# Layer boundary reordered, the end computed by token halves, the second weight unit split in halves, warm-up matmuls ahead

## The edit

1. Start: the second weight unit is loaded and split in two halves, each with an event of its own, and TensorE waits for the second half only at feature 4. VectorE clears `sq[:, 0]`, and TensorE runs three 512-column f32 matmuls on it ahead of the first unit.
2. Boundary (`post_pre` behind a feed-forward): the first token half of tile 7 is put ahead of the second half of the weight split on ScalarE and ahead of the first on VectorE; the second root, and its reciprocal, come earlier at all four boundaries.
3. End (`final_down`): tiles 6 and 7 of `mlp_down2` are computed by token halves as at the boundaries; sums and transposes of the first 256 tokens stand among the matmuls of the second half, most transposes of the second half stand ahead of and behind its sums; the output has a buffer of its own, `xout`, and its last quarter is stored from ScalarE's queue.

```diff
--- before.py
+++ after.py
@@ -196,6 +196,7 @@
             return [sb(*it) for it in items]
 
         xin, = stage([("xin", [P, TT, DM])])
+        xout = sb("xout", [P, TT, DM], F32, base + 4 * 2 * MLP_GROUP * SEQ)
         cqH, cqL, misc, rope, prob, qF, kF, vF, cB, vM, constR = stage([
             ("cqH", [P, 5, SEQ], F32R), ("cqL", [P, 5, SEQ], F32R), ("misc", [P, SEQ]), ("rope", [P, 2, SEQ]), ("prob", [P, 2, 1280]),
             ("qF", [P, 4, SEQ]), ("kF", [P, 4, SEQ]), ("vF", [P, TT, 512]), ("cB", [P, 2, 2, SEQ]), ("vM", [P, TT, 512]),
@@ -427,7 +428,8 @@
             first_weights(2)
             for k in range(4, KT):
                 features(k)
-            load("even_in", 1, 1, 1)
+            sp.dma_start(raw[1][:, 0:SLOT // 2], dram["even_in"][1, :, 0:SLOT // 2]).then_inc(*tick("second_loaded", "in.second", 16))
+            sp.dma_start(raw[1][:, SLOT // 2:], dram["even_in"][1, :, SLOT // 2:]).then_inc(w_in[1], 16)
             sp.dma_start(const[:], dram["const"]).then_inc(*tick("loaded_const", "in.const", 16))
             sp.dma_start(vec[:, 8:], dram["vec"][:, 8:]).then_inc(*tick("loaded_vec", "in.vec", 16))
             for name, units, _w in STREAMS:
@@ -454,11 +456,12 @@
                         for s in range(2):
                             sp.wait_ge(w_split, i * 2 + (n0 + s - 1))
                             load(name, n0 + s, i * 2 + s, s)
-            for t in range(TT):
+            for t in range(3):
                 for half in range(2):
                     sp.wait_ge(*at(f"out.copied{t}.{half}"))
-                sp.dma_start(dram["out"][t * P:(t + 1) * P, :], xin[:, t, :]).then_inc(*tick("stored", f"out.stored{t}", 16))
-            sp.wait_ge(*at(f"out.stored{TT - 1}"))
+                sp.dma_start(dram["out"][t * P:(t + 1) * P, :], xout[:, t, :]).then_inc(*tick(f"stored{t}", f"out.stored{t}", 16))
+            for t in range(TT):
+                sp.wait_ge(*at(f"out.stored{t}"))
 
 
         @block.tensor
@@ -614,6 +617,8 @@
             def pre_within(tag):
 
                 def within(tl, k):
+                    if (tl, k) == (0, 4) and tag != "mlp2":
+                        pe.wait_ge(w_split, 2)
                     if tl == 1 and k == 0 and tag != "mlp2":
                         pe.wait_ge(*at("in.const"))
                         token_sums(tag, f"{tag}.ss")
@@ -806,8 +811,11 @@
                 if k == 4:
                     pe.wait_ge(w_split, 1)
                 pe.wait_ge(*at(f"mix_pre0.u{k}"))
+            pe.wait_ge(*at("warm.zero"))
+            for n in range(3):
+                mm(bank[6][:], sq[:, 0, 0:P], sq[:, 0, :], start=True, stop=True)
             first_unit(0, first_ready, None)
-            pe.wait_ge(w_split, 2)
+            pe.wait_ge(*at("second.lo"))
             unit_tiles(1, KT, hH, hL, 2, within=pre_within("mix_pre0"))
             for t in range(32, 9 * 16):
                 u, tl, k = t // 16, t % 16 // 8, t % 8
@@ -1250,18 +1258,64 @@
             for g in range(2):
                 stream2(f"mlp_up{g}", first="mlp2" if g == 0 else None)
                 stream_down(f"mlp_down{g}", MLP_GROUP, up=f"mlp_up{g}", per=4)
-            stream_down("mlp_down2", MLP_GROUP)
-            token_sums("final", "mlp_down2.tile3.ss", looped("mlp_down2", 4) - 1)
-            pe.wait_ge(*at("mlp_down2.tile3.gain", looped("mlp_down2", 4) - 1))
-            for t in range(TT):
-                for half_ in range(2):
-                    j = 2 * t + half_
-                    if j == 7:
-                        pe.wait_ge(*at("out.copied0.0"))
-                    for kk in range(4):
-                        last = nc.tensor.transpose(bank[(4 + j) % 7][:, kk * P:(kk + 1) * P],
-                                                   y[:, 4 * half_ + kk, t * P:(t + 1) * P], ident)
-                    last.then_inc(*tick("out_pe", f"out.turned{t}.{half_}"))
+            def turned(t, ks):
+
+                for kk in ks:
+                    last = nc.tensor.transpose(bank[(5, 0)[t % 2] + kk // 4][:, kk % 4 * P:kk % 4 * P + P], y[:, kk, t * P:(t + 1) * P], ident)
+                return last
+
+            def final_down():
+
+                name, kt = "mlp_down2", MLP_GROUP
+                n0 = UNIT0[name]
+
+                def in_half(b, s, k, f, start, stop):
+                    c = slice(k * P, k * P + P)
+                    return three(bank[b][:, token_half(f)], (wH[s][:, c], wL[s][:, c]),
+                                 (mH[:, k, token_half(f)], mL[:, k, token_half(f)]), start, stop, joined=True)
+
+                for a in range(3):
+                    pe.wait_ge(w_split, n0 + a + 1)
+                    tile_wait(name, a)
+                    if a < 2:
+                        unit_tiles(a % 2, kt, mH, mL, a, tiles=1, cols=P)
+                for k in range(kt - 2):
+                    c = slice(k * P, k * P + P)
+                    three(bank[2][:], (wH[0][:, c], wL[0][:, c]), (mH[:, k, :], mL[:, k, :]), k == 0, False, joined=True)
+                for k in range(kt - 2, kt):
+                    last = in_half(2, 0, k, 0, False, k == kt - 1)
+                last.then_inc(*tick("tail_pe", f"{name}.half6"))
+                pe.wait_ge(w_split, n0 + 4)
+                tile_wait(name, 3)
+                for k in range(kt):
+                    last = in_half(3, 1, k, 0, k == 0, k == kt - 1)
+                last.then_inc(*tick("tail_pe", f"{name}.half7"))
+                pe.wait_ge(*at(f"{name}.out6.0"))
+                for n in range(2 + kt):
+                    if n == 4:
+                        sums_of_half("final", name, 0)
+                    if n == 10:
+                        pe.wait_ge(*at("final.gain7.0"))
+                        for t in range(2):
+                            turned(t, range(KT)).then_inc(*tick("out_pe", f"out.turned{t}"))
+                    if n < 2:
+                        last = in_half(2, 0, kt - 2 + n, 1, False, n == 1)
+                    else:
+                        last = in_half(4, 1, n - 2, 1, n == 2, n == kt + 1)
+                    if n in (1, kt + 1):
+                        last.then_inc(mm_done, 1)
+                pe.wait_ge(*at("final.gain6.1"))
+                for t in range(2):
+                    for half_ in range(2):
+                        pe.wait_ge(*at(f"out.copied{t}.{half_}"))
+                turned(2, range(KT - 1))
+                turned(3, range(2))
+                sums_of_half("final", name, 1)
+                turned(3, range(2, KT - 1))
+                pe.wait_ge(*at("final.gain7.1"))
+                for t in range(2, TT):
+                    turned(t, (KT - 1,)).then_inc(*tick("out_pe", f"out.turned{t}"))
+            final_down()
 
 
         @block.scalar
@@ -1343,7 +1397,10 @@
                     if k == 0:
                         act.wait_ge(*at("in.gain"))
                     a(hH[:, k, :], x[:, k, :], ACT.Copy, scale=v("mix_pre0", k)).then_inc(*tick("norm_act", f"mix_pre0.hi{k}"))
-                hi(1, 0, 1)
+                act.wait_ge(*at("in.second"))
+                a(wH[1][:, 0:SLOT // 2], raw[1][:, 0:SLOT // 2], ACT.Copy).then_inc(*tick("first_act", "second.hi"))
+                act.wait_ge(w_in[1], 16)
+                a(wH[1][:, SLOT // 2:], raw[1][:, SLOT // 2:], ACT.Copy).then_inc(w_hi, 1)
                 for k in range(KT):
                     a(y[:, k, :], x[:, k, :], ACT.Square).then_inc(*tick("squares_act", f"mix_pre0.sq{k}"))
                 act.wait_ge(mm_done, 2)
@@ -1394,21 +1451,17 @@
                     n1 = UNIT0[name] + 1
                     act.wait_ge(w_in[1], n1 // 2 * 16 + 16)
                     act.wait_ge(mm_done, TILE0[prev] + 6)
-                    for f in range(2):
-                        cols = slice(f * SLOT // 2, (f + 1) * SLOT // 2)
-                        ins = a(wH[1][:, cols], raw[1][:, cols], ACT.Copy)
-                        if f:
-                            ins.then_inc(w_hi, 1)
-                        else:
-                            ins.then_inc(*tick("half_act", f"half.hi{n1}"))
+                    a(wH[1][:, 0:SLOT // 2], raw[1][:, 0:SLOT // 2], ACT.Copy).then_inc(*tick("half_act", f"half.hi{n1}"))
                 half_out(prev, down, 7, 0)
+                if down:
+                    a(wH[1][:, SLOT // 2:], raw[1][:, SLOT // 2:], ACT.Copy).then_inc(w_hi, 1)
                 half_root(post, 0)
                 half_out(prev, down, 6, 1)
                 for k in range(SPLIT_K):
                     high(k, token_half(0), f"{k}.0")
                     if k == 1:
                         half_out(prev, down, 7, 1)
-                    if k == 3:
+                    if k == 2:
                         half_root(post, 1)
                 for k in range(SPLIT_K, KT):
                     high(k, slice(0, SEQ), f"{k}")
@@ -1894,13 +1947,45 @@
                             a(mH[:, bass.ds(i * 4 + c, 1), :], y[:, 4 + c, :].unsqueeze(1), ACT.Copy)\
```

(107 more changed lines are left out.)

## The computation

```python
def rms_norm(x, w):
    xf = x.astype(jnp.float32)
    y = xf * lax.rsqrt(jnp.mean(xf * xf, axis=-1, keepdims=True) + RMS_EPS)
    return (y * w.astype(jnp.float32)).astype(x.dtype)
...
    x = x + _rms_norm(f, norm_ffn_post[layer])        # boundary to the next mixer's norm
...
        x = x + squared_relu_mlp(rms_norm(x, norm_mlp[i]), mlp_w_up[i], mlp_w_down[i])
    return rms_norm(x, norm_final)
```

## Baseline

| what | value |
|---|---|
| median of 3 runs | 2028.43 us (2027.0 to 2034.89) |
| profiled execution | 2026.57 us, span 2024.8 us, mean granted clock 0.998 |
| TensorE matmul busy | 1991.4 us (98%) |
| VectorE busy | 1147.7 us (57%) |
| ScalarE busy | 820.7 us (41%) |
| chain that ended last | PE 87%, DVE 6%, ACT 3%, issue 1%, DMA 1% |

### One profiled run, no edit

How to read it: one execution, slowest core, us unless ns; L and a number is a source line. 1 busy time by engine, 2 the same in 40 slices (tenths; PEclk the granted TensorE clock), 3 DMA queues, 4 the chain that set the end, 5 groups by cost and what they waited for, 6 DMA issues and landing times.

```text
span 2024.8 us, 29881 instructions
## 1 busy us (share of the span) xinstructions
PE 1991.4 (98%) x11849; PEld 1605.7 (79%) x11849; DVE 1147.7 (57%) x1891; ACT 820.7 (41%) x1286; POOL 3.8 (0%) x6
## 2 busy tenths in 40 slices
PE   8999999999999999999999999999999999999998
PEld 6776698888888887788888888777777578888887
DVE  5555467633655765657643655876666565424532
ACT  5447454333333454554333333543443432212322
POOL 0000000000000000000000000000000000000000
PEclk9999999999999999999999999999999999999999
DMA  5112023223223211122222324111111122223221
GB/s 191 63 53 84 22 84 104 93 93 106 96 73 123 68 60 67 63 84 84 99 90 102 104 73 145 42 43 44 64 43 43 43 84 104 104 84 104 88 99 62
DMA packets 26847, 165.56 MB, mean 82 GB/s; under 512 B 3184, under 2 KB 3312, under 8 KB 10736
## 3 DMA queue, kind: packets, MB, share of 16 engines
q1 hardware_dynamic: 25872, 162.21, 23.1%
q10 hardware_dynamic: 864, 1.78, 0.3%
HBM read 160.83 MB, written 2.10 MB: 80 GB/s over the span
## 4 chain that ended last, share of the span: by engine, by line
PE 87%; DVE 6%; ACT 3%; issue 1%; DMA 1%; SPq 0%; DVEq 0%; ACTq 0%
PE bank L471 25%; PE bank L473 24%; PE bank L472 24%; PE bank L1119 2%; PE bank L740 1%; PE bank L943 1%; ACT wH L1270 1%; PE bank L767 1%; PE bank L967 1%; ACT hH L1270 1%; PE bank L520 1%; DVE hL L2007 1%; PE bank L756 1%; PE bank L691 1%; PE bank L1208 1%
## 5 line engine op out<-in xcount | busy, mean ns | idle before, releaser
L471 PE MATMUL bank<-hH,wH 128*128 128x512 f32 x1368 | 552.4, 404 | 7.9 <-DVE hL L1969 7.3
L473 PE MATMUL bank<-hH,wL 128*128 128x512 f32 x1368 | 534.0, 390 | 0.0
L472 PE MATMUL bank<-hL,wH 128*128 128x512 f32 x1368 | 533.4, 390 | 0.0
L1270 ACT ACTIVATE wH<-raw 128x2048 fp32r<-128x2048 f32 (+3 forms) x198 | 293.7, 1494 | 116.4 <-PE bank L473 104.8
L471 PEld LDWEIGHTS bank<-hH,wH 128*128 128x128 f32 x1368 | 257.9, 188 | 73.5 <-issue 19.8
L473 PEld LDWEIGHTS bank<-hH,wL 128*128 128x128 f32 x1368 | 257.7, 188 | 54.8
L472 PEld LDWEIGHTS bank<-hL,wH 128*128 128x128 f32 x1368 | 258.2, 189 | 46.5
L1918 DVE TENSOR_TENSOR wL<-raw,wH 128x2048 fp32r<-128x2048 f32 x97 | 222.0, 2288 | 127.9 <-ACT wH L1270 127.9
L472 PE MATMUL bank<-mL,wH 128*128 128x512 f32 x592 | 229.6, 388 | 0.0
L473 PE MATMUL bank<-mH,wL 128*128 128x512 f32 x592 | 229.6, 388 | 0.0
L471 PE MATMUL bank<-mH,wH 128*128 128x512 f32 x592 | 229.6, 388 | 0.0
(11 more groups left out here) (338 smaller groups left out, 2820.7 us busy)
## 6 DMA issues: line engine op xcount, KB each, us to landing
raw<-in_ffn_up SPq DMA_DIRECT2D x44, 1024.0 KB, 4.8
raw<-in_mlp_up SPq DMA_DIRECT2D x16, 1024.0 KB, 4.8
raw<-in_mlp_down SPq DMA_DIRECT2D x16, 1024.0 KB, 4.8
raw<-in_ffn_down SPq DMA_DIRECT2D x16, 768.0 KB, 4.3
raw<-in_odd_in SPq DMA_DIRECT2D x12, 1024.0 KB, 4.8
raw<-in_dn_qkv SPq DMA_DIRECT2D x12, 1024.0 KB, 4.8
raw<-in_ffn_down SPq DMA_DIRECT2D x16, 640.0 KB, 3.8
raw<-in_even_in SPq DMA_DIRECT2D x8, 1024.0 KB, 4.9
```

Of the source, the lines that this page charges most:

```text
L471: mm(out, a, c, start=first, stop=False, skip_group_check=joined)
L472: mm(out, a, d, start=False, stop=False, skip_group_check=joined)
L473: return mm(out, b, c, start=False, stop=last, skip_group_check=joined)
L1270: return nc.scalar.activation(out, in_, func, **kw)
```

## Measured

The edit hardly moved the run time (-0.43%).

| | before | after |
|---|---|---|
| median of 14 runs | 2028.36 us | 2020.67 us (2018.63 to 2024.54) |
| profiled execution | 2026.57 us, span 2024.8 us | 2019.70 us, span 2017.7 us |

The ratio after to before is 0.9957, 95% interval 0.9947 to 0.9967: 8.7 us less (6.7 to 10.8), and 7.7 us less between the medians. The forecast was 3.9 us less than the median before.

The account below looks back on a forecast made before the run. TensorE was taken to bound the kernel, busy 1991.4 of 2024.8 us, leaving only waits and the tail. Start -1.1, boundaries -1.5 and end -1.2 sum to -3.8 us: 2024.5 us predicted, between 2020.5 and 2028.5.

Parts of the forecast that it names:

- the boundaries between layers: Layer boundaries: making tile 7's output first removes most of a 2.3 us wait for its square, 1.5 us less.
- the warm-up: Kernel start: matmuls ahead of the first unit bring the clock up earlier; up to 1.8 us free, 0.6 counted.
- A discount that was not due: Boundaries: the delayed second half of the weight split pushes VectorE's next work back, so 1.5 of 2.3 us is won.
- The start: Kernel start: 0.6 us for an earlier full clock and 0.5 for the halved second weight unit, 1.1 us less.
- the second weight unit by halves: Kernel start: halving the second unit cuts the 0.52 us wait for its low part, 0.5 us less.
- The end: Kernel end: sums, transposes and narrower matmuls move ahead of the last matmul, two stores outstanding rather than four, 1.2 us less.
- Slower by transposes that delay the last tile and waits that only move: Whole kernel: nothing gained at start, boundaries or end, 2.9 us of added TensorE work remain, 2031 us; chance of slower 0.03.

## Afterwards

### Why the forecast was half of what came

**The main cause: the boundaries between layers, a term sized at 1.5 us that was worth more than three times that.** With the new order at the layer boundaries put in alone the kernel took 4.9 us less (2.6 to 7.3), out of 8.7 (6.7 to 10.8) for the whole change; with start and end alone it took 2.0 less (0.2 to 3.9). In the traces the four boundaries, each cut from the token sums of the first half behind a layer to the sums of the next norm, give 5.5 of the 7.0 us between the spans. The measured 2020.67 us lies just inside the forecast's range of 2020.5 to 2028.5, which is owed to the width of the range and not to its sum of 3.8 us. Direction and place were as forecast for every term but the warm-up's; the failed step is the size of the boundary term. Two things were missing in it, and a third was missing from the whole forecast:

- A discount that was not due. TensorE waited 2.3 us in the two boundaries behind a feed-forward for the square of tile 7's first half. The forecast took a third off, because the delayed half of the weight split would push VectorE's next work back. VectorE's first scaling did come later, 0.86 us behind the start of the spread (the matmuls that copy the reciprocal of the root to all partitions) instead of 0.64, but TensorE was still at the matmuls of the other token half and began the next norm's products at 1256.42 us without a wait, their first high part being ready at 1256.19. With this order alone both boundaries came to 32.8 us, against 33.9 for the one that ran at full clock before: 1.1 us less, where the wait was 1.17.
- A wait that was left out. The same two boundaries waited 0.49 and 0.62 us for the reciprocal of the second half's root. With the first wait gone and the reciprocal at its old place that wait grew to 0.8 each; with both changed it is gone and the boundaries take 32.0 us. The other two boundaries won 0.2 us each by the earlier root. The forecast spoke of no gain from it. At full clock the four boundaries together give 4.1 us in the traces (twice 1.88 and twice 0.17).
- The granted clock. In the kernel before it stood at half (0.50) for 3.40 us behind the wait in the first of the two boundaries, which made this stretch 1.37 us longer than its twin. The forecast had no term for such falls: it held that only TensorE's waits and the tail can be won, as TensorE is busy 1991.4 of 2024.8 us, but its matmuls in these 3.40 us, at half the clock, count as busy too.

On the clock the traces agree. All three kernels that kept the wait unfilled at the first of these boundaries show half clock behind it, and none of the five that shortened or filled it does; at the second boundary one of three does, and none of the five. In every trace the granted clock is 0.50 or 1.00, with values between only where a window holds both. The Trainium skill, page "TensorE: Matmul & The Clock Gate", Part 1, says that the array's clock has two states, half by default and full once activity releases it. The traces agree; by that, 3.40 us at half clock would hold 1.7 us of full-clock work, an estimate from the window's length; measured were 1.37.

What the clock is worth on the average is seen better in the granted clock of every timed run than in single traces. Nine runs of the kernel before were granted 0.999 of the full clock and took 2025.5 to 2026.3 us; the seven runs of the kernel after with the same figure took 2019.7 to 2021.8. That is 5.5 us less between the medians at about the same clock: work that came earlier. The rest of the 8.7, some 3 us, goes with the clock; it is an estimate, since a thousandth of the clock is 2 us of the span. In the mean over all runs the granted clock was 0.9984 after, and 0.9968 and 0.9973 in the two sets of runs of the kernel before that were timed beside the experiments.

The boundaries alone did not bring this. With their new order alone the mean was 0.9970 beside 0.9968. With their waits for the square filled by idle matmuls it was 0.9970 too, and the kernel took 1.0 us more (0.8 less to 2.8 more); no fall stood at the boundaries in its trace, but the clock fell at the end instead. With the wait for the reciprocal and the one ahead of the last sums filled as well the mean was 0.9986 beside 0.9973, and the kernel took 1.4 us less (3.2 less to 0.2 more). So the 1.37 us belong to the traced execution and are not shown to be part of the average gain of the boundaries. That the clock stays up only when the rests at the boundaries and at the end are both gone fits these means; which rest counts for how much stays open.

**The start: 1.1 us forecast, 0.68 in the trace.** The forecast named the mechanism (the warm-up brings the clock up, the input's last four features limit what that is worth) and credited the warm-up with 0.6 and the second weight unit by halves with 0.5. The matmuls of the fifth of the eight feature tiles began at 14.66 us, as before, after a wait of 1.08 for its low part, so between these two traces the warm-up earned nothing. All 0.68 came from the second unit: before, its first matmul started 0.91 us after the last one of the first unit (0.52 of it counted as a wait), after, 0.23. With start and end changed alone the clock fell again behind the warm-up and nine matmuls ran at half clock, and the start took 25.68 us against 25.66. With the old start this stretch took from 25.72 to 26.77 us in six traces, longer where the second unit landed later (its split began between 15.82 and 16.89 us); with the new one 25.66 and 25.68 in two, so 0.68 is one pair of executions and not an average. Nor is the warm-up shown to be worthless in every execution: in one trace of the old start thirteen matmuls ran at half clock, and the fifth feature began at 15.49 us, 1.3 us after its low part was ready.

**The end: 1.2 us forecast, 0.87 in the trace.** Sums, half of the transposes and the narrower matmuls added 3.35 us ahead of the end of the last product (forecast 2.9), and the stretch behind it went from 12.04 to 7.82 us. The last scaled tile came 4.0 us behind the last product, as forecast, and from there to the end it was 3.8 us instead of 4.5, with two stores outstanding rather than four. The term was 0.3 too high: the moved work cost TensorE 0.5 more than forecast, and the stores gave 0.7 rather than 0.5.

**Slower by transposes that delay the last tile and waits that only move:** it did not happen. Counted from the norm sums ahead of the MLP, the last tile's scaling ended 0.2 us earlier than before (forecast 0.7), and PE's waits at the two boundaries behind a feed-forward fell from 3.4 to 0.7 us.

### What to carry to other kernels

Cut two traces at events that both hold and compare stretch by stretch: here five stretches that the change did not touch agree to 0.03 us in sum between the traces before and after, while whole runs of one kernel differ by several microseconds, so a term of 1 us is seen in a stretch and lost in the time. Check the untouched stretches each time: in four other traces one of them was 1.5 to 5.9 us longer. Size a wait from all the waits of its stage, the next one in line included, since taking away the first lets the next grow. And look at the granted clock right behind each rest of TensorE: two stretches of the same work that differ in length are the place to look. What such a fall is worth on the average is then read from the granted clock of all runs, not from one trace.

### What the runs showed of the hardware

A rest of TensorE of little over 1 us (1.11 to 1.32, the waits for the square) was followed by half clock in four of six cases. At the old end, where TensorE rests 2.17 us for the last sums, three of the five traces that leave this rest unfilled have half clock behind it, two have none. Windows of the kernel with the boundary order alone, from its last sums on, and of the kernel with all waits filled:

```profile
2012.90:2016.00 3.10, 3.06 (x19) 3.06 (x20) 0.49 (x2) 0.95 (x2) 0.00 (x0) 0.70 0.00 0
2016.00:2018.00 2.00, 2.00 (x14) 2.00 (x13) 1.12 (x2) 0.75 (x2) 0.00 (x0) 0.62 0.32 131
```

```profile
2014.00:2023.90 9.90, 4.60 (x40) 4.37 (x40) 3.18 (x5) 3.01 (x5) 0.00 (x0) 0.85 0.54 214
```

In the first the sums and transposes ran partly at half clock, and the stretch from the norm sums ahead of the MLP to the end took 352.31 us instead of 351.33 (the second's clock fell only behind its last matmul, from 2020.95 on). With the boundary waits filled and this rest left, the same stretch took 353.30 us, against 351.35 in the kernel before for the same instructions.

In the six traces with the old start 8, 8, 8, 9, 10 and 13 matmuls began before the granted clock rose, for the same instructions. The Trainium skill, page "TensorE: Matmul & The Clock Gate", Part 1, calls the number of slow matmuls at a kernel's start run-variable. These traces agree.

The stretch of the delta-rule layer, which no kernel here changed, took 383.3 us in four traces and 384.8, 386.2, 386.3 and 389.2 in the other four; no other stretch varied as much between the traces. In the longest of them the clock stood at half for 13.65 us, in the four short ones for 3.41.
